# Output projection, residual, second norm and router logits as one pass over tiles of 128 tokens

**Profiler page.** One profiled execution on the slowest core, in us unless ns is written; L12 is line 12 of the kernel. 1 busy time (PEld: TensorE's weight loads), 2 busy tenths in 40 slices (PEclk: granted clock), 3 DMA queues, 4 the chain that ended last, 5 costly groups with the idle time before them and its releaser, 6 DMA issues.

```text
span 3016.6 us, 35476 instructions; the slowest of 8 cores (2942.4 to 3016.6 us)
## 1 busy us (share of the span) xinstructions
PE 2128.7 (71%) x11645; PEld 1249.5 (41%) x11645; DVE 1361.9 (45%) x2553; ACT 1212.4 (40%) x2065; POOL 932.8 (31%) x742
## 2 busy tenths in 40 slices
PE   7978876786766774797688667587559999997000
PEld 7974322333434574533233333447434444443000
DVE  0023543537575433444353676643462222222777
ACT  0033543657772133544366776313102222222333
POOL 0001211123333421011111333252136555554444
PEclk9999988898887766998798888686669999999555
DMA  4453699911005203449993000340044646544787
GB/s 157 157 146 102 99 141 130 146 26 22 1 11 152 107 32 91 137 62 139 139 139 63 11 12 1 91 168 35 26 158 162 222 172 219 177 167 136 277 303 276
DMA packets 94020, 363.13 MB, mean 120 GB/s; under 512 B 30347, under 2 KB 30987, under 8 KB 79760
## 3 DMA queue, kind: packets, MB, share of 16 engines
q0 software_dynamic: 50720, 179.51, 29.0%
q1 hardware_dynamic: 43120, 181.35, 17.8%
HBM read 559.80 MB, written 133.69 MB: 230 GB/s over the span
## 4 chain that ended last, share of the span: by engine, by line
PE 55%; ACT 13%; DVE 12%; DMA 10%; issue 9%; POOL 0%; another core or an unknown queue 0%; SPq 0%; DVEq 0%; ACTq 0%; POOLq 0%
PE ps L1721 8%; PE ps L678 7%; PE ps L406 5%; PE ps L1728 5%; DMA wqk<-w_qk 4%; PE ps L1382 4%; DMA yab<-ypair 4%; PE ps L1433 3%; PE ps L956 3%; PE ps L1439 3%; PE ps L946 3%; PE ps L719 2%; PE ps L652 2%; PE ps L700 2%; DVE ost L1865 2%
## 5 line engine op out<-in xcount | busy, mean ns | idle before, releaser
L1721 PE MATMUL ps<-W,hTb 128*128 128x512 bf16 x1264 | 307.1, 383 | 16.7 <-DVE hTb L1782 14.4
L678 PE MATMUL ps<-hT,wqk 128*128 128x512 bf16 x1024 | 252.1, 403 | 74.7 <-DMA wqk<-w_qk 64.7
L817 DVE SCALAR_TENSOR_TENSOR P<-ps,bias 128x256 f32<-128x256 f32 (+4 forms) x384 | 199.5, 570 | 78.9 <-PE ps L700 63.6
L1681 POOL DMA_INDIRECT W<-wbf,wid_u x158 | 159.1, 1007 | 228.7 <-PE ps L1721 141.5
L760 ACT ACTIVATE Pt<-P 128x768 bf16<-128x768 f32 (+2 forms) x192 | 163.8, 873 | 112.6 <-DVE P L817 110.8
L946 PE MATMUL ps<-hT,wq 128*128 128x512 bf16 x768 | 194.7, 413 | 14.3 <-ACT sig L1059 8.0
L1771 ACT ACTIVATE yst<-ps 128x512 f32<-128x512 f32 x158 | 93.9, 597 | 250.7 <-PE ps L1728 125.9
L678 PEld LDWEIGHTS ps<-hT,wqk 128*128 128x128 bf16 x1024 | 101.3, 103 | 216.0 <-issue 118.9
L1721 PEld LDWEIGHTS ps<-W,hTb 128*128 128x128 bf16 x1264 | 119.2, 98 | 155.8 <-issue 34.5
L406 PE MATMUL ps<-scT,wst 128*128 128x3 f32 x768 | 164.0, 353 | 17.1 <-DMA wst<-w_mod 17.1
L1728 PE MATMUL ps<-W,uTb 128*128 128x512 bf16 x632 | 162.6, 380 | 16.3 <-issue 12.6
(11 more groups left out here) (265 smaller groups left out, 4432.9 us busy)
## 6 DMA issues: line engine op xcount, KB each, us to landing
wbf<-w POOLq DMA_DIRECT2D x48, 1024.0 KB, 26.0
yab<-ypair SPq DMA_DIRECT2D x32, 1024.0 KB, 6.9
wst<-w_mod SPq DMA_DIRECT2D x12, 2048.0 KB, 8.2
bias<-biasg SPq DMA_DIRECT2D x16, 1408.0 KB, 21.2
xst<-x SPq DMA_DIRECT2D x32, 512.0 KB, 4.6
xres<-x SPq DMA_DIRECT2D x32, 512.0 KB, 13.3
x<-xres SPq DMA_DIRECT2D x32, 512.0 KB, 2.9
xt<-x SPq DMA_DIRECT2D x32, 512.0 KB, 7.7
```

The costliest lines, as they stand in the source:

```text
L678: i = pe.e.matmul(bank(6 + x), wqk[w][:, k, x * 128:(x + 1) * 128], hT[:, k, tsl], start=k == 0, stop=k == 7)
L817: i = e.scalar_tensor_tensor(dst, src, 0.125, bi, ALU.mult, ALU.add)
L1681: pool.e.indirect_dma_start(out=dst[n % NSTR][:], out_offset=None, in_=src, in_offset=bass.IndirectOffsetOnAxis(ap=wid_u[:, n:n + 1], axis ...
L1721: i = pe.e.matmul(bank(b_ + n % 2), hTb[n % 2][:, k, :], W13[n % NSTR][:, base_ + k * 512:base_ + (k + 1) * 512], start=k == 0, stop=k == 7)
```

**Starting point.**

| what | before |
|---|---|
| median of 3 runs | 3054.71 us (3028.69 to 3076.47) |
| the profiled execution, its own time | 3018.2 us |
| its span on the slowest core | 3016.6 us |
| PE busy | 2128.7 us, 71% |
| DVE busy | 1361.9 us, 45% |
| ACT busy | 1212.4 us, 40% |
| POOL busy | 932.8 us, 31% |
| chain that ended last, by engine | PE 55%, ACT 13%, DVE 12%, DMA 10%, issue 9% |
| granted TensorE clock in 948 to 1006 us (p3), 1006 to 1100 us (p4) | 0.94, 0.65 of full |

**Task.**

```python
h = _rms(x, norm_mix[l]) * (1.0 + sc_a) + sh_a
...
x = x + ga_a * (jnp.concatenate([na_out, hg_out], axis=-1) @ w_out[l])
...
h = _rms(x, norm_ffn[l]) * (1.0 + sc_f) + sh_f
x = x + ga_f * _hier_moe(h, w_grp[l], b_grp[l], w_exp[l], b_exp[l], w1[l], w3[l], w2[l])
...
def _hier_moe(h, w_grp, b_grp, w_exp, b_exp, w1, w3, w2):
    ...
    g_logits = (t @ w_grp + b_grp).astype(F32)
    g_prob = jax.nn.softmax(g_logits, axis=-1)
    g_sel = jnp.argmax(g_logits, axis=-1)
    ...
    e_logits = (t @ w_exp + b_exp).astype(F32).reshape(-1, N_GROUPS, EXPERTS_PER_GROUP)
    e_in = jnp.take_along_axis(e_logits, g_sel[:, None, None], axis=1)[:, 0]
    top_v, top_i = lax.top_k(e_in, TOP_K)
    w_top = jax.nn.softmax(top_v, axis=-1) * g_w
```

**Modification.** The stages p3 and p4 become one stage p4. In step i TensorE projects tile i, transposes tile i-2 of the residual sum without scaling it, and once in four tiles multiplies a transposed group of 512 tokens by the router's weights, which are now the stationary operand (wrA, 20 columns, scaled once by A_f). The small result is turned back to tokens, and 1/rms and the constant part of the shift are applied to the 20 logits. VectorE multiplies by the gate and also adds x, which GpSimd did before; only 8 tiles of x are held. The replication of a per-channel vector over the partitions needs 8 matmuls and one copy, without diagonal tiles from VectorE. The router's small arithmetic is done once for both batches, in dsp, and the gate of the final residual is replicated by TensorE and ScalarE during dsp. The casts of the experts' weights are issued at half the density in attention (16 for each batch), and 8 of them in the recurrence. The diff, cut to its core (the lines removed with p3, the old p4 and its router arithmetic are those of the listing above; the router arithmetic moved into dsp_dve unchanged but for 32 tiles instead of 16 at a time):

```diff
-        A = Arena(nc, "p3", mix_end)
-        xres = A.take("xres", [128, NT, D], F32)
+        A = Arena(nc, "p4", mix_end)
+        xres = A.take("xres", [128, 8, D], F32)
         garep = A.take("garep", [128, D], F32)
-        tmp = [A.take("tmp%d" % i, [128, 512], F32) for i in range(4)]
-        res_end = A.at
-        Dg = [A.take("Dg%d" % i, [128, 128], F32) for i in range(2)]
-
-        A = Arena(nc, "p4", res_end)
-        junk4 = A.take("junk4", [128, D], BF16)
-        Dm4 = [A.take("Dm4_%d" % i, [128, 128], F32) for i in range(3)]
-        h32 = [A.take("h32_%d" % i, [128, 8, 128], F32) for i in range(3)]
-        Dg4 = [A.take("Dg4_%d" % i, [128, 128], F32) for i in range(2)]
-        rt = A.take("rt", [128, NT, 64], F32)
-        Lall = A.take("Lall", [128, NT, 20], F32)
         Arep = A.take("Arep", [128, D], F32)
         shrep = A.take("shrep", [128, D], F32)
+        tmp = [A.take("tmp%d" % i, [128, 512], F32) for i in range(4)]
+        junk4 = A.take("junk4", [128, D], BF16)
+        x1T = [A.take("x1T%d" % i, [128, 8, 512], F32) for i in range(2)]
+        lgT = [A.take("lgT%d" % i, [20, 512], F32) for i in range(2)]
+        wrA = A.take("wrA", [128, 8, 20], F32)
+        lconst = A.take("lconst", [128, 20], F32)
...
-                elif kind == "va" and st[1] < 24:
+                elif kind == "va" and st[1] % 2 == 0 and st[1] < 32:
                     pool.wait_ge(*when(PE, "va", b, st[1]))
-                    w_cast(pool, 8 * b + st[1] // 3, st[1] % 3)
+                    i = st[1] // 2
+                    w_cast(pool, 8 * b + i // 3, i % 3)
...
+                    if h == 1:
+                        i = 16 + 2 * g + dr
+                        w_cast(pool, 8 * b + i // 3, i % 3)
...
+        def rep_pe(pe, tag, col):
+            claim(pe, [6, 7], (DVE, ("rep", tag)))
             for kc in range(8):
+                i = pe.e.matmul(PS[3][:, kc * 128:(kc + 1) * 128], col(kc).to_broadcast([128, 128]), ident32[:], start=True, stop=True)
+            i.then_inc(*done(PE, "rep", tag))
+        def rep_dve(dve, tag, dst):
+            dve.wait_ge(*when(PE, "rep", tag))
+            dve.e.tensor_copy(dst[:], PS[3][:]).then_inc(*done(DVE, "rep", tag))
+        def p4_sp(sp, b):
             enter(sp, ("hg", b))
+            def x_load(i):
+                if i >= 8:
+                    sp.wait_ge(*when(X1S[i % 8], b, i - 8))
+                    sp.wait_ge(*when(DVE, "hn", b, i - 8))
+                    sp.wait_ge(*when(PE, "tr", b, i - 8, 1))
+                sp.e.dma_start(out=xres[:, i % 8, :], in_=x_d[b, i * 128:(i + 1) * 128, :]).then_inc(*done(XR[i], b))
+            for i in range(8):
+                x_load(i)
+            for i in range(NT + 4):
+                if i < NT:
+                    sp.wait_ge(*when(DVE, "x1", b, 2 * i + 1))
+                    sp.e.dma_start(out=x1_d[b * SEQ + i * 128:b * SEQ + (i + 1) * 128, :], in_=xres[:, i % 8, :]).then_inc(*done(X1S[i % 8], b, i))
+                t = i - 4
+                if 0 <= t and t + 8 < NT:
+                    x_load(t + 8)
+                if 0 <= t:
+                    sp.wait_ge(*when(POOL, "hst", b, t))
+                    sp.e.dma_start(out=h_d[b * SEQ + t * 128:b * SEQ + (t + 1) * 128, :], in_=hst[t % 3][:]).then_inc(*done(HS[t % 3], b, t))
+        def p4_pool(pool, b):
             enter(pool, ("hg", b))
+            for i in range(NT + 3):
+                t = i - 3
+                if t >= 0:
+                    pool.wait_ge(*when(DVE, "rep", ("sh", b)))
+                    pool.wait_ge(*when(DVE, "hn", b, t))
+                    if t >= 3:
+                        pool.wait_ge(*when(HS[t % 3], b, t - 3))
+                    pool.e.tensor_tensor(hst[t % 3][:], hs32[t % 2][:], shrep[:], ALU.add).then_inc(*done(POOL, "hst", b, t))
+            V.here(POOL, "end", ("p4", b))
+        def p4_pe(pe, b):
             enter(pe, ("hg", b))
+            rep_pe(pe, ("ga", b), lambda kc: modT[:, 16 + kc, b:b + 1])
             pe.wait_ge(*when(WO, b))
+            for i in range(NT + 5):
+                if i < NT:
+                    for nh in range(2):
+                        r = 2 * (i % 2) + nh
+                        claim(pe, [r], (DVE, ("p3t", b, 2 * i + nh)))
+                        for kc in range(8):
+                            o = pe.e.matmul(bank(r), mixT[:, kc, i * 128:(i + 1) * 128], wo[:, kc, nh * 512:(nh + 1) * 512], start=kc == 0, stop=kc == 7)
+                        o.then_inc(*done(PE, "p3", b, 2 * i + nh))
+                if i == 0:
+                    rep_pe(pe, ("A", b), lambda kc: A_f[:, kc, b:b + 1])
+                if i == 1:
+                    rep_pe(pe, ("sh", b), lambda kc: modT[:, 24 + kc, b:b + 1])
+                if i == 2:
+                    claim(pe, [6], (DVE, ("lconst", b)))
+                    for k in range(8):
+                        o = pe.e.matmul(bank(6)[:, 0:20], modT[:, 24 + k, b:b + 1].to_broadcast([128, 128]), wr32[:, k, :], start=k == 0, stop=k == 7)
+                    o.then_inc(*done(PE, "lconst", b))
+                t = i - 2
+                if 0 <= t < NT:
+                    pe.wait_ge(*when(DVE, "x1", b, 2 * t + 1))
+                    for h in range(2):
+                        claim(pe, [4 + h], (ACT, ("x1T", b, t, h)))
+                        for k in range(4):
+                            o = pe.e.transpose(bank(4 + h)[:, k * 128:(k + 1) * 128], xres[:, t % 8, (4 * h + k) * 128:(4 * h + k + 1) * 128], ident32[:])
+                        o.then_inc(*done(PE, "tr", b, t, h))
+                g = (i - 6) // 4
+                if i >= 6 and i % 4 == 2:
+                    pe.wait_ge(*when(ACT, "x1T", b, 4 * g + 3, 1))
+                    pe.wait_ge(*when(DVE, "wrA", b))
+                    claim(pe, [6], (ACT, ("lgT", b, g)))
+                    for k in range(8):
+                        o = pe.e.matmul(bank(6)[0:20, :], wrA[:, k, :], x1T[g % 2][:, k, :], start=k == 0, stop=k == 7)
+                    o.then_inc(*done(PE, "lgm", b, g))
+                g = (i - 7) // 4
+                if i >= 7 and i % 4 == 3:
+                    lg_turn(pe, b, g)
+            V.here(PE, "end", ("p4", b))
+        def lg_turn(pe, b, g):
+            pe.wait_ge(*when(ACT, "lgT", b, g))
+            claim(pe, [7], (DVE, ("lg", b, g)))
+            for q in range(4):
+                o = pe.e.matmul(bank(7)[:, q * 20:(q + 1) * 20], lgT[g % 2][:, q * 128:(q + 1) * 128], ident32[0:20, 0:20], start=True, stop=True)
+            o.then_inc(*done(PE, "lgt", b, g))
+        def p4_act(act, b):
+            enter(act, ("hg", b))
+            e = act.e
+            for i in range(NT + 4):
+                t = i - 1
+                if 0 <= t < NT:
+                    act.wait_ge(*when(DVE, "x1", b, 2 * t + 1))
+                    if t:
+                        act.wait_ge(*when(ACT, "p4sq", b, t - 1))
+                    e.activation(junk4[:], xres[:, t % 8, :], AF.Square, accum_out=ssq[:, t:t + 1]).then_inc(*done(ACT, "p4sq", b, t))
+                    act.wait_ge(*when(ACT, "p4sq", b, t))
+                    e.activation(rstd[:, t:t + 1], ssq[:, t:t + 1], AF.Sqrt, bias=epsb[:], scale=1.0 / D).then_inc(*done(ACT, "p4sqrt", b, t))
+                t = i - 2
+                if 0 <= t < NT:
+                    g = t // 4
+                    if g >= 2:
+                        act.wait_ge(*when(PE, "lgm", b, g - 2))
+                    for h in range(2):
+                        act.wait_ge(*when(PE, "tr", b, t, h))
+                        e.activation(x1T[g % 2][:, 4 * h:4 * h + 4, (t % 4) * 128:(t % 4 + 1) * 128], bank(4 + h).rearrange("p (k c) -> p k c", c=128), AF.Copy).then_inc(*done(ACT, "x1T", b, t, h))
+                if i >= 6 and i % 4 == 2:
+                    g = (i - 6) // 4
+                    if g >= 2:
+                        act.wait_ge(*when(PE, "lgt", b, g - 2))
+                    act.wait_ge(*when(PE, "lgm", b, g))
+                    e.activation(lgT[g % 2][:], bank(6)[0:20, :], AF.Copy).then_inc(*done(ACT, "lgT", b, g))
+            V.here(ACT, "end", ("p4", b))
+        def p4_dve(dve, b):
             enter(dve, ("hg", b))
+            e = dve.e
+            for k in range(8):
+                o = e.tensor_scalar(wrA[:, k, :], wr32[:, k, :], A_f[:, k, b:b + 1], None, ALU.mult)
+                o.then_inc(*(done(DVE, "wrA", b) if k == 7 else done(DVE)))
+            rep_dve(dve, ("ga", b), garep)
+            dve.wait_ge(*when(DVE, "rep", ("ga", b)))
+            def lg_add(g):
+                dve.wait_ge(*when(PE, "lgt", b, g))
+                dve.wait_ge(*when(DVE, "lconst", b))
+                for q in range(4):
+                    t = 4 * g + q
+                    o = e.scalar_tensor_tensor(Lall[:, b * NT + t, :], bank(7)[:, q * 20:(q + 1) * 20], rstd[:, t:t + 1], lconst[:], ALU.mult, ALU.add)
+                    o.then_inc(*(done(DVE, "lg", b, g) if q == 3 else done(DVE)))
+            for i in range(NT + 3):
```

(141 more changed lines are left out.)

96 lines of the change are left out of this document (1 added, 95 removed).

**Estimate beforehand.** TensorE was taken to bound the changed stages. Savings of about 145 us in the stages, 8 in router arithmetic, 14 in gate replication and 25 from casts, about 190 us off 3055, gave 2865 us, range 2805 to 2935.

**After the run.** New time over old: 0.904, so faster.

The changed kernel took 2789.14 us (median of 4 runs, 2740.89 to 2893.74) where the kernel before, with one more run, took 3065.59 us. The ratio is 0.904, with a 95% interval of 0.883 to 0.926: faster by about 10%. Ratios and their intervals, here and in the experiments, leave out the executions in which a part of the chip ran in a slower state; the medians hold them all. The profiled execution after took 2760.89 us, with a span of 2759.4 us.

The account below looks back on a forecast made before the run.

Parts of the forecast that it names:

- Where the change acts, TensorE sets the time: Merged projection and router stage: all TensorE work, other engines' work hidden behind it; each batch pays 145 to 150 us, not 221.
- The way to the other side: Merged stage: TensorE at reduced clock, nearly 12 us a tile, casts delay the recurrence's loads; near 3070 us, no separate chance.
- The merged stage would run at the full rate: Merged stage, per tile: 3.5 us of projection, 2.0 of transposes and 2.0 of router matmuls, 7.5 us together.
- The 221 us: Kernel before, each batch: time from the start of the projection to the first transfer that the next batch waits for.
- the 145 us: Low end of 145 to 150 us per batch: sixteen tiles at 120 us, about 25 for start, replications and tail.
- the transposes, priced at 2.0 us: Merged stage: a tile's transposes take 2.0 us if as fast as the same fp32 passes in the first norm.
- The router matmuls, priced at 2.0 us: Merged stage: estimated 2.0 us a tile, from the same pass price, four times the columns and groups of four tiles.
- Start and tail: Merged stage: start, replications and the tail add about 25 us to the 120 us of sixteen tiles.
- Thinner casts should give back part of the 64.7 us: Attention: TensorE waited 64.7 us for attention weights; thinner casts were taken to give back 25 us.
- The router arithmetic once for both batches: Router's arithmetic: doing it once was estimated to save some 8 us more.
- The replicated gate off the path: Behind the dispatch: the gate's replication, 17 us, leaves the path, counted as 14 us.
- VectorE at about 3.9 us a tile: Merged stage: four half-width operations of about 0.65 us and one of 1.28; under 5 us with small ones, not binding.

**Why the kernel got faster, and where the prediction was wrong.**

The main cause is that TensorE no longer waits inside each tile of the norm and router stage, which also gives it back its clock. Before, it transposed a tile, waited 1.65 us for the scaled copies and only then multiplied them by the router's weights; a tile took about 8 us at a mean granted clock of 0.64, in between the two levels of 1.2 and 2.4 GHz. With nothing changed in the kernel before but this order, so that the next tile is transposed during the wait, the time from the first replication of batch 0 to the first matmul of the next norm fell from 234 to 170 us and the tile to between 3.6 and 3.8 us, at a clock of 0.97 within the loop. That is 64 of the 102 us that the whole change takes off this stage, and the same 64 us came off in batch 1, 128 us in all. The rest in batch 0 comes in two steps: 21 us from this reordered old form to the new router part in a stage of its own (149 us), with the 11 us of router arithmetic that left the batch among them, and 18 us from there to the merged stage (131 to 133 us). The changed kernel has no wait in its period either, since the projection fills it, and its clock there is 1.00. The Trainium skill, TensorE: Matmul & The Clock Gate, section "What's actually happening", puts it so that "the default state is throttled, and activity releases the throttle"; the two traces agree with that, as the same passes ran at 0.64 with waits and at 0.97 without.

The second cause lies outside the stage. Moving the casts of the experts' weights alone took 34 and 36 us off attention and recurrence in the two batches, with a ratio of 0.971 for the kernel: the median time to land of the attention weights fell from 20.0 to 9.6 us, and TensorE's wait for them from 64.7 to 3.8 us on the core read here (core 3, as in the numbers below).

The prediction, point by point:

- "Where the change acts, TensorE sets the time", the merged stage is all TensorE work and the other engines hide behind it: right. The chain of a period has only TensorE in it, and with the residual given back to GpSimd the stage stayed within 1 us.
- The way to the other side, a merged stage at the reduced clock with nearly 12 us a tile and late loads in the recurrence, did not come: the clock in the period was 1.00, and attention and recurrence got shorter.
- The merged stage would run at the full rate, with 7.5 us a tile, and each batch would fall from 221 to 145 to 150 us: the mechanism was right, the size off. A tile took 6.37 us (25.48 us for four) and the stretch from the first replication to the next load went from 227 to 127 us. The 221 us began only behind the gate's replication, while the 145 us held it, which hid 6 us of gain in each batch. The mis-sized term is the transposes, priced at 2.0 us from the two-pass matmuls of the first norm; as transposes they are one record each and took 0.87 us. With ordinary matmuls in their place, the stage grew by 13.4 us. The router matmuls, priced at 2.0 us, took 1.74 us (6.97 for four tiles), and the turning back of their result, 0.25 us a tile, had no price. Start and tail were 25 us as forecast: 126.8 us less 16 times 6.37.
- "Thinner casts should give back part of the 64.7 us", taken as 25 us: this is the step that failed most. They gave back 70.6 us alone on core 3, more than all of the waits. A part of it is clock: in the kernel before, after a wait of 12.7 us for weights, the next 16 projection matmuls took 5.53 us instead of 3.63 us, and with the casts moved the granted clock over attention and recurrence of batch 0 was 0.87 instead of 0.85 and TensorE was busy for 505.9 instead of 510.5 us. Nothing in the rows spoke for taking only a part of the wait: casts came about every 7.5 us and took 26.0 us to land (median), so they piled up, and at twice that distance, some 15 us, with 11.2 us to land, one was mostly done before the next began.
- The router arithmetic once for both batches, 8 us: about 7 us. In batch 0, 14.0 us between the last router matmul and the next load fell to 3.1 us; in batch 1 the same arithmetic over 32 tiles took some 4 us longer.
- The replicated gate off the path, 14 us: about 10 us, because the wait for the first gather of tokens, 3.42 us, came to the front, so that 19.6 us from the last big step of the dispatch on VectorE to the first expert matmul became 9.9 us.
- VectorE at about 3.9 us a tile, under 5 us with the small operations, so that it doesn't bind: right in that it didn't bind, but too low. Its addition of x took 1.09 us for a half tile on average where 0.65 us was assumed, and it was busy for 5.1 of 6.37 us (20.4 to 20.8 of 25.5 us in four tiles).
- The range, 2805 to 2935 us, lay too high for a measured 2789 us. On core 3 the span fell by 257 us where the terms come to 192: the stages with the arithmetic and the gate gave 31 us more than their 167, and the casts 50 us more than their 25, against 18 us by which the expert blocks and the final norm were longer, with the same instructions.

The merge itself, which gave the change its name, is worth less than it looks: with the new router part in a stage of its own behind the projection, projection and router part of batch 0 together took 149 instead of 131 to 133 us. That is 18 of 102 us.

What stays open: whether the slow transposes of that version with two stages, 1.94 us instead of 1.11 us behind waits of 0.5 and 1.3 us, come from the waits alone or also from transposes keeping the clock up less than matmuls do. No run here tells these apart. Nor was the old router form, in the right order, tried inside the merged stage, so what the new form is worth there is known for its transposes alone, 27 us.

**What to carry to other kernels.**

A short wait in every tile on the engine that sets the time can cost more than itself: here there were 16 waits of 1.65 us, 26 us, and taking them out gave 64 us. Look at the granted clock of such a loop, and first put the next tile's independent work into the wait, without changing the computation. Background transfers that share the time with loads on the critical path should be spread over all stages that have the bandwidth; when the row of waits names a load, price the whole wait and the slow matmuls after it. Compare the interval between two such transfers with the time that one takes to land. And when an fp32 matmul against the identity becomes a transpose, count its records before pricing it.

**What the runs showed of the hardware.**

An fp32 transpose of 128 by 128 was one record and took about 0.11 us (0.87 us for 8), while the matmul form of the same turn was two records and about 0.22 us (1.78 us from one start to the next for 8, with ordinary matmuls in the changed kernel, against 0.87 us).

VectorE's fp32 addition of two operands in SBUF, 128 by 512, took 0.694 us with the projection and the new router part in two stages, where GpSimd did nothing meanwhile, and 1.085 us on average in the merged stage. The average hides two kinds. On every core, 46 of its 64 additions in the merged stage took 0.69 us, and the 18 that shared more than a microsecond with an addition of GpSimd took 1.62 to 2.40 us. One of each kind on core 3 of the changed kernel, and the instruction of GpSimd beside the long one:

```profile
984.61 2.40 DVE L1490 TENSOR_TENSOR xres<-xres,tmp 128x512 f32<-128x512 f32 x1
...
987.71 0.69 DVE L1490 TENSOR_TENSOR xres<-xres,tmp 128x512 f32<-128x512 f32 x1
```

```profile
984.10 2.35 POOL L1382 TENSOR_TENSOR hst<-hs,shrep 128x1024 bf16<-128x1024 f32 x1 [3.68 <-DVE hs L1506]
```

The long one ends 0.56 us after GpSimd's, which is most of the 0.69 us that it needs alone. The multiplication that reads 128 by 1024 from SBUF twice took 1.278 us before, 1.511 us on average in the merged stage, 2.156 us there with the residual added by GpSimd, and 2.295 us in the stage of its own. In these traces the overlap counts, and not how much GpSimd does in all: on core 3 of the changed kernel 14 of the 16 in batch 0 took 1.28 us with GpSimd idle, and the two beside one of its additions 3.40 and 2.80 us. These are the groups of the version with two stages on its slowest core, from 912 to 1050 us:

```profile
L1505 DVE SCALAR_TENSOR_TENSOR hs<-xres,rstd,Arep 128x1024 f32<-128x1024 f32 x16 | 36.7, 2295 | 4.2 <-DVE rstd L1501 2.2 <-POOL hst L1374 1.8
...
L1486 DVE TENSOR_TENSOR xres<-xres,tmp 128x512 f32<-128x512 f32 x32 | 22.2, 694 | 3.3
L1481 DVE TENSOR_TENSOR tmp<-ps,garep 128x512 f32<-128x512 f32 x32 | 22.1, 692 | 8.1 <-PE ps L1386 8.1
```

The product with one operand in PSUM took 0.69 us in every version, in the kernel before too, where nearly all of them ran beside an addition of GpSimd. The Trainium skill, SBUF — State Buffer, section "Who interferes with whom", says that a VectorE instruction with two SBUF inputs contends with a GpSimd instruction that reads SBUF; these durations agree with it in which instructions were lengthened and when.
